# Local attention scores stacked on 128 rows, and SGU values in two passes of two weight tiles

**Profiler page.** The page is one execution under the profiler, slowest core; times in us unless marked ns, Lnnn a source line. Parts: engine busy times, 40 slices in busy tenths (PEclk is TensorE's granted clock), DMA queues, the critical chain, the costliest instruction groups (busy, mean ns, idle before and its releaser), DMA issues.

```text
span 2399.8 us, 29628 instructions
## 1 busy us (share of the span) xinstructions
PE 2228.7 (93%) x11452; PEld 1867.6 (78%) x11452; DVE 1133.2 (47%) x1614; ACT 810.4 (34%) x1241; POOL 558.4 (23%) x292
## 2 busy tenths in 40 slices
PE   4899998999999699999899979999999999978996
PEld 4678887788887598899778868778778778766885
DVE  6953232442431733343435453564655555554444
ACT  3134544112012323323323134454454454443311
POOL 1321221333433022222233222111111111112320
PEclk9999999999999699999999989999999999998998
DMA  8111112111431111111131121001001001003101
GB/s 335 44 46 69 70 70 71 44 36 53 163 143 44 80 40 40 36 36 36 36 149 38 42 97 55 36 26 44 35 26 44 35 26 44 35 18 132 44 18 70
DMA packets 33459, 150.38 MB, mean 63 GB/s; under 512 B 3777, under 2 KB 3777, under 8 KB 31330
## 3 DMA queue, kind: packets, MB, share of 16 engines
q1 hardware_dynamic: 23840, 93.52, 10.8%
q10 hardware_dynamic: 9538, 55.68, 6.1%
HBM read 128.15 MB, written 21.04 MB: 62 GB/s over the span
## 4 chain that ended last, share of the span: by engine, by line
PE 82%; DVE 11%; issue 4%; ACT 2%; DMA 0%; POOL 0%; DVEq 0%; SPq 0%; ACTq 0%; POOLq 0%
PE psG L310 21%; PE psG L312 21%; PE psG L311 21%; PE psA L310 3%; PE psA L1745 3%; PE psA L312 2%; PE psA L311 2%; DVE FTL L2024 1%; PE psA L1729 1%; PE psA L1728 1%; PE psA L1652 1%; DVE FP L2009 1%; DVE M L860 1%; DVE AL L813 1%; PE psA L398 1%
## 5 line engine op out<-in xcount | busy, mean ns | idle before, releaser
L310 PE MATMUL psG<-AH,WH 128*128 128x512 f32 x2112 | 855.4, 405 | 64.1 <-DVE AL L813 29.0
L312 PE MATMUL psG<-AH,WL 128*128 128x512 f32 x2112 | 834.2, 395 | 0.0
L311 PE MATMUL psG<-AL,WH 128*128 128x512 f32 x2112 | 833.4, 395 | 0.0
L297 POOL TENSOR_SCALAR WH<-RAW 128x1024 fp32r<-128x1024 f32 x144 | 168.3, 1169 | 1754.9 <-PE psG L310 1284.8
L310 PEld LDWEIGHTS psG<-AH,WH 128*128 128x128 f32 x2112 | 403.2, 191 | 154.0 <-issue 29.8
L312 PEld LDWEIGHTS psG<-AH,WL 128*128 128x128 f32 x2112 | 402.3, 190 | 88.2
L311 PEld LDWEIGHTS psG<-AL,WH 128*128 128x128 f32 x2112 | 404.2, 191 | 73.7
L299 POOL TENSOR_TENSOR WL<-RAW,WH 128x1024 fp32r<-128x1024 f32 x144 | 390.3, 2710 | 12.0
L1895 ACT ACTIVATE FTH<-psA 128x512 fp32r<-128x512 f32 (+1 forms) x160 | 88.6, 554 | 199.3 <-PE psA L1745 198.6
L2024 DVE TENSOR_TENSOR FTL<-psA,FTH 128x512 fp32r<-128x512 f32 (+1 forms) x160 | 102.0, 637 | 102.2 <-ACT FTH L1895 99.4
L2009 DVE CUSTOM_DVE_ANT_0 FP<-psA,CB 128x256 f32<-128x256 f32 (+7 forms) x128 | 96.9, 757 | 70.1 <-PE psA L1731 69.7
(11 more groups left out here) (305 smaller groups left out, 2980.8 us busy)
## 6 DMA issues: line engine op xcount, KB each, us to landing
RAW<-w_tiles SPq DMA_DIRECT2D x144, 512.0 KB, 3.2
gates<-SIG ACTq DMA_DIRECT2D x16, 512.0 KB, 2.9
park<-X ACTq DMA_DIRECT2D x2, 4096.0 KB, 11.1
CB<-fox_c ACTq DMA_DIRECT2D x8, 1024.0 KB, 4.6
X<-xT SPq DMA_DIRECT2D x4, 1024.0 KB, 12.0
WADA_SCALE<-w_ada SPq DMA_DIRECT2D x1, 4096.0 KB, 24.2
WADA_SHIFT<-w_ada SPq DMA_DIRECT2D x1, 4096.0 KB, 33.9
WADA_GATE<-w_ada ACTq DMA_DIRECT2D x1, 4096.0 KB, 16.4
```

What stands on the lines that cost most here:

```text
L297: nc.gpsimd.tensor_scalar(WH[:, i, :], RAW[:, i % RAW_SLOTS, :], 1.0, 0.0, ALU.mult, ALU.add).then_inc(w_high, 1)
L310: first = nc.tensor.matmul(out, wh, xh, start=start, stop=False)
L311: nc.tensor.matmul(out, wh, xl, start=False, stop=False)
L312: return first, nc.tensor.matmul(out, wl, xh, start=False, stop=stop)
```

**Old kernel.**

- median of three runs: 2405.28 us (2401.43 to 2405.40)
- the profiled execution: 2401.78 us, span 2399.8 us
- granted TensorE clock, mean: 0.970
- busy: TensorE 93%, VectorE 47%, ScalarE 34%, GpSimd 23%
- 200 to 232 us (local attention): TensorE busy 32.00 of 32.00 us, clock 1.00, VectorE 9.96, ScalarE 16.17
- 400 to 425 us (into the SGU values): TensorE busy 21.28 of 25.00 us, clock 0.93
- 425 to 462 us (out of them): TensorE busy 33.29 of 37.00 us, clock 0.91
- 462 to 513 us (ZA tiles, spatial products): TensorE busy 51.00 of 51.00 us, clock 1.00, VectorE 38.03

**Reference program.**

```python
proj = h @ w_in[l]
q, k, v, z_a, u_b, v_b, z_b, g_logits = jnp.split(proj, SPLIT_IDX, axis=-1)
...
y_a = _swa_with_sinks(q, k, v, sinks[l]) * jax.nn.silu(z_a)
y_b = _chunked_spatial_gating(gelu(u_b), gelu(v_b), ln_v_g[l], ln_v_b[l], w_s[l], b_s[l])
y_b = y_b * jax.nn.silu(z_b)
gates = jax.nn.sigmoid(g_logits)

def _swa_with_sinks(q, k, v, sinks):     # 8 blocks of 128 queries, 2 kv heads x 4 query heads of 64
    scores = jnp.einsum('bnqkgd,bnjkd->bnkgqj', qb, kb) / sqrt(64)   # j: previous and own block, 256 keys
    probs = softmax(concat([where(valid, scores, NEG), sink]))[..., :-1]
    return jnp.einsum('bnkgqj,bnjkd->bnqkgd', probs, vb)

def _chunked_spatial_gating(u, v, ln_g, ln_b, w_s, b_s):             # 8 blocks of 128 tokens, 4 groups
    vn = _layernorm(v, ln_g, ln_b)
    sv = jnp.einsum('gts,bnsgc->bntgc', tril(w_s), vn) + b_s
    return u * sv
```

**Modification.** Scores: the high and the low part of one head's Q (64 rows each) stand one above the other in 128 rows (`QX`), against K's high part twice (`SKA`), and then against K's low part above or below zeros (`SKB`): two matmuls on 128 rows in place of three on 64. ScalarE rounds the next block in the even unit, behind the gate's sigmoid, and VectorE takes its part in the odd unit, ahead of its wait for the exponentials. Values: two passes, each over two tiles with 256 columns; the first unit of the first pass stands in the last attention unit, where no gemm half stood. The order of the weight tiles follows. Spatial products, and VectorE's reading of them, come one tile later.

```diff
+    SKA = sb("SKA", [P, 2, 2, 2 * P], 207, F32R)
+    SKB = sb("SKB", [P, 2, 2, 2 * P], 211, F32R)
+    QX = sb("QX", [P, 2, 2, 4, P], 176, F32R)
...
@@ pe_swa
-                        _, l = three(psA[:, bank, (j % 2) * 256:(j % 2 + 1) * 256], QSH[rows_, i // 2, j, :], QSL[rows_, i // 2, j, :],
-                                     KSH[rows_, i // 2, :], KSL[rows_, i // 2, :], False, j % 2 == 1)
+                        out, q = psA[:, bank, (j % 2) * 256:(j % 2 + 1) * 256], QX[:, i // 2, r, j, :]
+                        nc.tensor.matmul(out, q, SKA[:, i // 2, r, :], start=False, stop=False)
+                        l = nc.tensor.matmul(out, q, SKB[:, i // 2, r, :], start=False, stop=j % 2 == 1)
...
                     gemm(pe, u + (T_G + 1), u + (U_G + 1), (T_G + i + 1) % 4, (i + 1) % 2, halves=(0,))
+                else:
+                    pe_tokens(pe, T_VB, U_VB, [2, 3], 1, (0,))
                 pe.wait_ge(pt_ready, u + 1)
...
@@ pe_sgu
-        pe.wait_ge(prob_ready, 16)
-        nc.tensor.matmul(psA[:, 0, 0:1], mat("ident"), COLS[:, 0:1], start=True, stop=True).then_inc(tile_begun, 1)
-        pe_tokens(pe, T_VB, U_VB, [2, 3, 0, 1], 0, 4)
-        nc.tensor.matmul(psA[:, 0, 0:1], mat("ident"), COLS[:, 0:1], start=True, stop=True).then_inc(tile_begun, 3)
+        pe_tokens(pe, T_VB, U_VB, [2, 3], 0, (1,))
+        pe_tokens(pe, T_VB + 2, U_VB + 2, [0, 1], 2, (0, 1))
         for j in range(4):
-            gemm(pe, T_ZA + j, U_ZA + j, (T_ZA + j) % 4, j % 2, begun=1)
-            if j == 0:
-                pe.wait_ge(ws_ready, 1)
-            for n in (2 * j, 2 * j + 1):
...
+            gemm(pe, T_ZA + j, U_ZA + j, (T_ZA + j) % 4, j % 2, begun=2 if j == 0 else 1)
+            if j:
+                pe_spatial(pe, j - 1)
...
@@ pe_gating
             gemm(pe, T_U + j, U_U + j, (T_U + j) % 4, (U_U + j) % 2, release=j == 7)
+            if j == 0:
+                pe_spatial(pe, 3)
...
@@ act_swa, cut
-            nc.scalar.activation(QSH[:, b, :, :], Q[:, :, bass.ds(n * P, P)], ACT.Copy)
+            for r in range(2):
+                hs = slice(64 * r, 64 * r + 64)
+                nc.scalar.activation(QX[hs, b, r, :, :], Q[hs, :, bass.ds(n * P, P)], ACT.Copy)
             nc.scalar.activation(VSH[:, b, :, :], V[:, bass.ds(n, 2), :], ACT.Copy)
-            nc.scalar.activation(KSH[:, b, :], K[:, bass.ds(n * P, 2 * P)], ACT.Copy).then_inc(qs_high, 1)
+            for r in range(2):
+                hs = slice(64 * r, 64 * r + 64)
+                for half in range(2):
+                    l = nc.scalar.activation(SKA[64 * half:64 * half + 64, b, r, :], K[hs, bass.ds(n * P, 2 * P)], ACT.Copy)
+            l.then_inc(qs_high, 1)
...
@@ act_swa, body: the cut of the next block goes from behind the exponentials of the odd unit to here
                 act.dma_start(gates[u], SIG[:, i % 2, :]).then_inc(gate_stored[i % 2], 16)
+                if r == 0 and not (last and i == 2):
+                    cut(n + 1, (i // 2 + 1) % 2)
...
@@ dve_swa, cut
+            for r in range(2):
+                hs, to = slice(64 * r, 64 * r + 64), slice(64 * (1 - r), 64 * (1 - r) + 64)
+                nc.vector.tensor_tensor(QX[to, b, r, :, :], Q[hs, :, bass.ds(n * P, P)], QX[hs, b, r, :, :].bitcast(F32), ALU.subtract)
             nc.vector.tensor_tensor(VSL[:, b, :, :], V[:, bass.ds(n, 2), :], VSH[:, b, :, :].bitcast(F32), ALU.subtract)
+            for r in range(2):
+                hs = slice(64 * r, 64 * r + 64)
+                l = nc.vector.tensor_tensor(SKB[hs, b, r, :], K[hs, bass.ds(n * P, 2 * P)], SKA[hs, b, r, :].bitcast(F32), ALU.subtract)
+            l.then_inc(qs_ready, 1)
...
@@ dve_swa, body
                 nc.vector.tensor_tensor(SDIF[:, b, :], NM[:, b, :], SINK[:, 4 * r:4 * r + 4], ALU.add).then_inc(nm_ready, 1)
+                if r == 1 and not (last and i == 3):
+                    cut(n + 1, (i // 2 + 1) % 2)
                 dve.wait_ge(exp_done, u + 1)
...
-                if r == 1 and not (last and i == 3):
-                    cut(n + 1, (i // 2 + 1) % 2)
...
@@ dve_sgu: statistics of four blocks behind the third unit of values and of four behind the fourth
-        for v in range(4):
+        for v in (2, 3):
...
```

More of the change, by code:

```diff
@@ L116, in build @@
     K = sb("K", [P, P + S], 160)
-    KSH = sb("KSH", [P, 2, 2 * P], 164.5, F32R)
-    KSL = sb("KSL", [P, 2, 2 * P], 166.5, F32R)
+    SKA = sb("SKA", [P, 2, 2, 2 * P], 207, F32R)
+    SKB = sb("SKB", [P, 2, 2, 2 * P], 211, F32R)
     V = sb("V", [P, 1 + NB, P], 169)
@@ L121, in build @@
     M2 = sb("M2", [P, S], 180)
-    QSH = sb("QSH", [P, 2, 4, P], 176, F32R)
-    QSL = sb("QSL", [P, 2, 4, P], 180, F32R)
+    QX = sb("QX", [P, 2, 2, 4, P], 176, F32R)
     VSH = sb("VSH", [P, 2, 2, P], 184, F32R)
@@ L469, in body @@
                 u, n, r = it * 4 + i, it * 2 + i // 2, i % 2
-                rows_ = slice(64 * r, 64 * r + 64)
                 if r == 0:
@@ L506, in pe_swa, with pe_tokens @@
         body(3, False, True)
-    def pe_tokens(pe, t, u, tiles, begun, n_units, b0=None):
+    def pe_tokens(pe, t, u, tiles, begun, units, b0=None):
         width = len(tiles) * P
@@ L516, in pe_tokens @@
         pe.wait_ge(w_split, t + len(tiles))
-        for v in range(n_units):
+        for v in units:
             b = (b0 + v) % 2
@@ L530, in pe_sgu, with pe_spatial @@
     def pe_sgu(pe):
-        pe.wait_ge(prob_ready, 16)
-        nc.tensor.matmul(psA[:, 0, 0:1], mat("ident"), COLS[:, 0:1], start=True, stop=True).then_inc(tile_begun, 1)
-        pe_tokens(pe, T_VB, U_VB, [2, 3, 0, 1], 0, 4)
-        nc.tensor.matmul(psA[:, 0, 0:1], mat("ident"), COLS[:, 0:1], start=True, stop=True).then_inc(tile_begun, 3)
+        pe_tokens(pe, T_VB, U_VB, [2, 3], 0, (1,))
+        pe_tokens(pe, T_VB + 2, U_VB + 2, [0, 1], 2, (0, 1))
         for j in range(4):
-            gemm(pe, T_ZA + j, U_ZA + j, (T_ZA + j) % 4, j % 2, begun=1)
-            if j == 0:
-                pe.wait_ge(ws_ready, 1)
-            for n in (2 * j, 2 * j + 1):
[L541 to L547, removed]
+            gemm(pe, T_ZA + j, U_ZA + j, (T_ZA + j) % 4, j % 2, begun=2 if j == 0 else 1)
+            if j:
+                pe_spatial(pe, j - 1)
+    def pe_spatial(pe, j):
+        if j == 0:
+            pe.wait_ge(ws_ready, 1)
+        for n in (2 * j, 2 * j + 1):
+            pe.wait_ge(vn_ready, n + 1)
+            if n >= 2:
+                pe.wait_ge(sv_read, n - 1)
+            for g in range(GROUPS):
+                gs = slice(g * P, (g + 1) * P)
+                _, l = three(psA[:, n % 2, gs], VNH[:, n % 2, gs], VNL[:, n % 2, gs], WSH[:, g, :], WSL[:, g, :], True, True)
+            l.then_inc(sv_full, 1)
     def pe_gating(pe):
@@ L656, in body @@
                 nc.scalar.activation(ESUM[:, i % 2, :], SDIF[:, i % 2, :], ACT.Exp).then_inc(exp_done, 1)
-                if r == 1 and not (last and i == 3):
-                    if not (first and i == 1):
-                        act.wait_ge(o_full, n * 2)
-                    act.wait_ge(kv_ready, 2)
-                    cut(n + 1, (i // 2 + 1) % 2)
                 act.wait_ge(t_full, u + 1)
@@ L699, in act_sgu @@
             act.wait_ge(psum_full, U_VB + v + 1)
-            nc.scalar.activation(GV[:, 2 * v:2 * v + 2, :].rearrange("p a f -> p (a f)"), unit((U_VB + v) % 2), ACT.Gelu).then_inc(psum_free, 1)
+            nb, cs = slice(4 * (v % 2), 4 * (v % 2) + 4), slice(v // 2 * 2 * P, (v // 2 + 1) * 2 * P)
+            nc.scalar.activation(GV[:, nb, cs], unit((U_VB + v) % 2).rearrange("p (n f) -> p n f", n=4), ACT.Gelu).then_inc(psum_free, 1)
         act.wait_ge(ln_stats, 1)
@@ L899, in cut @@
             dve.wait_ge(qs_high, n + 1)
-            nc.vector.tensor_tensor(QSL[:, b, :, :], Q[:, :, bass.ds(n * P, P)], QSH[:, b, :, :].bitcast(F32), ALU.subtract)
+            for r in range(2):
+                hs, to = slice(64 * r, 64 * r + 64), slice(64 * (1 - r), 64 * (1 - r) + 64)
+                nc.vector.tensor_tensor(QX[to, b, r, :, :], Q[hs, :, bass.ds(n * P, P)], QX[hs, b, r, :, :].bitcast(F32), ALU.subtract)
             nc.vector.tensor_tensor(VSL[:, b, :, :], V[:, bass.ds(n, 2), :], VSH[:, b, :, :].bitcast(F32), ALU.subtract)
-            nc.vector.tensor_tensor(KSL[:, b, :], K[:, bass.ds(n * P, 2 * P)], KSH[:, b, :].bitcast(F32),
-                                    ALU.subtract).then_inc(qs_ready, 1)
+            for r in range(2):
+                hs = slice(64 * r, 64 * r + 64)
+                l = nc.vector.tensor_tensor(SKB[hs, b, r, :], K[hs, bass.ds(n * P, 2 * P)], SKA[hs, b, r, :].bitcast(F32), ALU.subtract)
+            l.then_inc(qs_ready, 1)
         def body(it, last=False):
@@ L922, in body @@
                                         PTH[:, :, :].rearrange("p a f -> p (a f)").bitcast(F32), ALU.subtract).then_inc(pt_ready, 1)
+        for r in range(2):
+            nc.vector.memset(SKB[64 * (1 - r):64 * (1 - r) + 64, :, r, :].bitcast(F32), 0.0)
         dve.wait_ge(kv_ready, 2)
@@ L944, in dve_sgu @@
```

(19 more changed lines are left out.)

**Forecast.** TensorE was taken as the bound, by its spacing of starts in the attention; 7.5 - 1.5 + 13.7 = 19.7 us off 2405.3 gave about 2386 us, between 2379 and 2394.

**Outcome.** The edit saved 1.0% of the run time.

| | before | after |
|---|---|---|
| median of four runs | 2403.93 us | 2378.70 us (2378.11 to 2382.65) |
| ratio, 95% interval | | 0.990 [0.9882, 0.9917] |
| span of the profiled execution | 2399.8 us | 2376.0 us |
| granted TensorE clock, mean | 0.970 | 0.972 |

The kernel became 25.2 us faster; 19.7 were forecast, and the median lies 0.3 us under the range given. Where the time went is read from four marks: the first mask product of the attention, the last of its transposes, the first load of the gates for the merge, and the scaling after it.

A forecast was written before the change was run, and what follows sets the result against it.

The forecast's parts named there:

- TensorE's starts bound the attention: Local attention: TensorE starts matmuls without a gap, so the spacing of starts counts, 0.12 us for 256 columns, 0.23 for 512.
- The spacing of 0.12 us: Scores and values: products of 256 columns start 0.12 us apart, seen with 64 rows and assumed for 128.
- The way to slower that was named: Scores and values: weight load of 0.19 us sets the spacing on 128 rows; values 73 us, about 2420 us; slower 0.02.
- scores worth 7.5 us, minus 1.5: Attention: twelve products become eight in each of 16 units, saving 7.5 us; the moved and first block's rounding take back 1.5.
- The taken-back terms: Attention: losses of 1 us over seven blocks from VectorE's moved rounding and perhaps 0.5 us from the first block's rounding.
- VectorE's rounding in its wait of 2.09 us: Attention: five operations fill 2.2 us of VectorE's wait for the exponentials; 1 us taken back over seven blocks.
- the first block's rounding, priced at 0.5 us: First attention block: its rounding gets about 2 us longer and takes back perhaps 0.5 us.
- 13.7 us forecast: SGU values: total gain from ZA tiles beginning 10.8 us earlier and 2.9 us of half clock given back.
- 10.8 us for the waits: SGU values: waits for VectorE and GpSimd's weight splits go, so ZA tiles begin at 443.8 us instead of 454.57.
- 2.9 for the half clock: SGU values: 14 products at half clock behind the second wait give back 14 x 0.2 us.
- The spatial products "cost nothing" one tile later: Spatial products: TensorE's work is unchanged, and VectorE's statistics, 1.7 us longer, fit into the extra tile of 10.9 us.

**Why the prediction came out on the right side, and where it was too small.**

- **The main cause.** The kernel went from 2403.93 to 2378.70 us in two nearly equal parts: the local attention is 12.7 us shorter, the way through the SGU values to the spatial products 12.9. The score part alone, put into the kernel before, brought it to 2390.91 us; the values part alone to 2393.46. In the attention the gain is four products fewer in each unit and the end of four changes between 128-row and 64-row products, which together take 1.23 us a unit out of TensorE's queue. At the values it is three waits of TensorE that are gone, 2.4 us for VectorE and twice 3.7 us for GpSimd's weight splits, and the half clock behind the last of them, about 3 us.
- **That TensorE's starts bound the attention** held for the kernel before, where it was busy 32.00 of 32 us. It did not hold to the end: of 19.7 us that left its queue 12.7 left the time, as the probabilities then came late. Around the values the prediction had the waits as the bound, and it was they that went.
- **The spacing of 0.12 us holds on 128 rows** (0.12 us for scores and values in the trace after). The way to slower that was named, a spacing set by the weight load of 0.19 us, did not happen, though those loads fill the values stretch (34.00 of 34 us, as the products do).
- **The failed step: scores worth 7.5 us, minus 1.5.** The forecast multiplied the products saved by their spacing and put the rest of the scores' cost at nothing. The trace before already showed more: the steps from 128 rows to 64 and back were 0.1 to 0.2 us wider than the spacing, 0.8 us in each unit. When the kernel before kept 64 rows and made only eight products a unit, the attention shortened by 7.8 us only, and the wide steps stayed; with twelve products on 128 rows, the number of before, it shortened by 5.2 us. So the count is worth 7.5 to 7.8 us and the rows another 5, net of the added waits. The trace before also had it in its waits: TensorE's weight loads stood idle ahead of 64-row products 32 times, 9.5 us in all. The Trainium skill's page "TensorEngine Tiling (Array Packing)", section "Key Properties", says that a change of tiling mode, unlike a change of tile, drains the engine. If going from full 128-row products to 64-row ones is read as such a change, this case's traces agree, at 0.8 us for four changes; they show the lost time and not the mode itself.
- **The taken-back terms were too small.** VectorE's rounding in its wait of 2.09 us for the exponentials was forecast at 2.2 us of work and at 1 us of loss in all. Its five operations took 0.69, 0.69, 0.42, 0.42 and 0.42 us, 2.6 together, so VectorE reached the end of its wait 0.5 us late, TensorE stood still for 0.54 us ahead of the transposes of an odd unit, and an odd unit lasts 15.33 us where an even one lasts 14.85: about 3.4 us over seven. A second wait, about 0.2 us in every unit, was not forecast at all. By the starts, the wide steps behind the last score had held the half gemm that covers the softmax back by about 0.2 us, and without them it ends that much sooner. With the changed scores but VectorE's rounding put back behind the scaling of the probabilities, TensorE's wait for them was 6.8 us over the 16 units, against 3.3 before and 10.7 after: 3.5 us come without the rounding, and 3.9 with it. So the 19.7 us that left TensorE's queue became 12.7. Apart from that, the first block's rounding, priced at 0.5 us, held TensorE 1.2 us ahead of the first scores.
- **The values: 13.7 us forecast, 12.9 measured.** The forecast was 10.8 us for the waits and 2.9 for the half clock (14 x 0.2, which is 2.8); measured were 9.8 and 3.1. The 384 products stand 0.120 us apart, not 0.117, which is 46.1 instead of 44.9 us; the waits for VectorE and for GpSimd's two weight splits went, and with the last of them the half clock (granted clock 0.91 before from 425 to 462 us, 1.00 after from 397 to 483 us). The cause of the gain was named rightly. What the extra fill and the two passes each bring was not run apart.
- **The spatial products "cost nothing" one tile later** was right and told half of it: the gain needs them there. With them put back behind their own tile in the changed kernel, TensorE waits 0.8 and 1.7 us for the normalised blocks and runs at half clock after, 2385.00 us in all. Four blocks' statistics now follow the last unit of values instead of two, and the 3.7 us wait for GpSimd no longer hides the normalisation.

**What to carry to other kernels.**

Products that contract 64 rows among products of 128 rows cost more here than their number: look at the starts on both sides of each change of row count, and if high and low parts can stand above one another in 128 rows, both the count and the steps go. When a change takes time out of the engine that sets the pace, look at what that time covered; in the attention over a third of what left TensorE's queue came back as a wait for the softmax. Before moving VectorE's work out of such a wait, look at what GpSimd does in the place it would go to.

**What the runs showed of the hardware that was not expected.**

- Four changes between 128-row and 64-row products cost 0.8 us in a unit (2.88 us against 2.09 us at the plain spacing), whether the 64-row products in between were twelve or eight.
- VectorE operations with both inputs in SBUF stood still while GpSimd worked on tensors in SBUF: with the rounding behind the scaling of the probabilities, two subtractions of 64x256 that take 0.42 us each took 1.26 us beside a GpSimd rounding and 2.53 us beside a GpSimd subtraction of 2.44 us, and each ended 0.3 us behind GpSimd's, in all seven blocks where they met. The Trainium skill's page "SBUF — State Buffer", section "SBUF: two separate sides", says that VectorE with two SBUF inputs and a GpSimd operation that reads SBUF take turns by an exclusive lock held for a whole instruction. These traces agree. The operation that makes the low part of the transposed probabilities reads one input from PSUM: in the trace before it began at 271.68 us, amid a GpSimd rounding (271.01 to 272.06 us), ran on into the GpSimd subtraction from 272.14 us, and took its usual 1.23 us. The trace before had a case of the slow kind too: the first block's subtraction for Q took 2.25 us beside a GpSimd subtraction, where it took 0.69 us in other blocks.
- With the spatial products behind their own tile, a wait of TensorE of 1.68 us was followed by half clock (1.2 instead of 2.4 GHz) for some 7 us (granted clock 0.53 from 446.0 to 453.2 us, 512 columns 0.43 us apart), while the wait of 0.79 us 3 us before it was not (0.11 us for 128 columns in between). The length of the wait alone does not tell: in the trace before, the products behind a wait of 2.37 us stood at the full 0.23 us until the next wait, 1.5 us later.
